# Attention statistics by selection matmuls instead of a trip through memory, with a new order at the heads' boundaries and at the end of attention

### Which function is being tuned?

```python
# per group g, in streams of stride dil: nk = 128 keys back from each query
s = q @ k.T * HD ** -0.5 + bias             # masked to the band
m = max(s); p = exp(s - m); den = sum(p); o = p @ v / den; lse = m + log(den)
alpha = softmax(stack(lse_0, lse_1, lse_2)) # over the groups, per token and head
att_out = sum_g alpha_g * o_g
# the 4 new tokens: the same, one query each, keys gathered from the cache at the group's stride
```

### What does the change do?

The statistics no longer go through memory. VectorE spreads them over columns with 0/1 masks (dve_spread), two or three float32 matmuls with 0/1 matrices (a new input, pm) bring them to the other order (pe_gather), and the weights go back in the same way (pe_weights, dve_weights). With LAG 5 instead of 7 the values' products come two steps earlier. For head 3 VectorE scales the probabilities instead of GpSimd, and ScalarE copies the transposed ones out of PSUM (act_turned). The new tokens' products are made inside their own head, and their softmax within the last steps of attention instead of behind them. The load of head 2's projection weights is issued at step 24 instead of 20; retention's weights 2 and 3 at step 80, 4 and 5 at step 88. At the end of attention the new tokens' statistics come at step 92, and retention's first rotations later.

```diff
-    LAG = 7
+    LAG = 5
...
-    NEW_AT = [20 * h + 28 + 6 * g for h in range(4) for g in range(3)]
+    NEW_AT = [20 * h + (21 if h == 0 else 10) + 3 * g for h in range(4) for g in range(3)]
...
-        for i, it in enumerate((("kc1", h), ("smA", h), ("kc0", h), ("smQ", h))):
+        for i, it in enumerate((("smA", h), ("smQ", h), ("kc1", h), ("kc0", h))):
...
-    EARLY = {80: (0, 0), 82: (0, 1), 85: (1, 0), 87: (1, 1)}
-    EARLY_ADD = {80: (0, 0), 82: (0, 1), 90: (1, 0), 92: (1, 1)}
+    EARLY = {81: (0, 0), 83: (0, 1), 88: (1, 0), 90: (1, 1)}
+    ROPE = {85: (0, 0), 87: (0, 1), 93: (1, 0), 95: (1, 1)}
...
-    def pe_stats(h):
-        b = gbank(("lsp", h), ("lst", h))
-        pe.wait_ge(*at("exp", 20 * h + 19))
-        T.transpose(out=ps[0:64, b, 0:128], in_=stat[h % 2][:, 0:64], identity=identf).then_inc(*pe_tr("lsp", h))
+    def pe_gather(h):
+        b = gbank(("gth", h), ("own", h))
+        pe.wait_ge(*at("pm"))
+        pe.wait_ge(*at("ex", h))
+        for i in range(2):
+            T.matmul(ps[:, b, 16 * i:16 * (i + 1)], lhsT=ex0[:, 128 * i:128 * (i + 1)], rhs=in16, start=True, stop=True)
+        T.matmul(ps[:, b, 32:160], lhsT=to_wide, rhs=ex1, start=True, stop=True).then_inc(*pe_tr("gth", h))
 
     def pe_weights(h):
-        b = gbank(("wp", h), ("w", h))
-        pe.wait_ge(*at("wsi", h))
-        T.transpose(out=ps[:, b, 0:32], in_=wT, identity=identf[0:32, 0:32]).then_inc(*pe_tr("wp", h))
+        b = gbank(("wp", h), ("wx", h))
+        pe.wait_ge(*at("ey", h))
+        T.matmul(ps[:, b, 0:16], lhsT=ey0, rhs=by8, start=True, stop=True)
+        T.matmul(ps[:, b, 16:80], lhsT=to_four, rhs=ey1, start=True, stop=True).then_inc(*pe_tr("wp", h))
...
+            if s == 80:
+                pe_gather(3)
...
+            if s == 92:
+                pe_new_stats()
+            if s == 97:
+                pe_new_probs()
...
-            if s % 20 == 18 and s < NU:
-                pe_stats(s // 20)
-            if s % 20 == 5 and 20 < s < 100:
+            if s in (20, 40, 60):
+                pe_gather(s // 20 - 1)
+            if s % 20 == 2 and 20 < s < 100:
...
+    def act_turned(h, x_):
+        u = 20 * h + x_
+        n = segs(u)[1]
+        act.wait_ge(*at("pt", u))
+        if x_ >= 2:
+            act.wait_ge(*at("pv", u - 2))
+        else:
+            act.wait_ge(*at("pv", 20 * (h - 1) + 14 + x_))
+        A.copy(out=pT[x_ % 2][:, 0:n], in_=bankbf(turn_bank(u))[:, 0:n]).then_inc(*act_pt("pte", u))
+        if x_ < 4:
+            act.wait_ge(*at("av", h - 1, 3))
+            A.copy(out=pTw[:, 512 * x_:512 * (x_ + 1)], in_=bankbf(turn_bank(u))[:, 512:1024]).then_inc(*act_pt("pte", u + 16))
...
+    def dve_spread(h):
+        st = stat[h % 2]
+        dve.wait_ge(*at("pm"))
+        dve.wait_ge(*at("exp", 20 * h + 19))
+        dve.wait_ge(*at("kvo", "kc0", h))
+        V.tensor_tensor(out=ex0.rearrange("p (m j) -> p m j", j=8), in0=st[:, 0:32].unsqueeze(2).broadcast_to([128, 32, 8]),
+                        in1=by16.unsqueeze(1).broadcast_to([128, 32, 8]), op=ALU.mult)
+        V.tensor_tensor(out=ex1.rearrange("p (m i r) -> p m i r", i=4, r=4),
+                        in0=st[:, 32:64].rearrange("p (m r) -> p m r", r=4).unsqueeze(2).broadcast_to([128, 8, 4, 4]),
+                        in1=in4.unsqueeze(1).unsqueeze(3).broadcast_to([128, 8, 4, 4]), op=ALU.mult).then_inc(*dve_cmb("ex", h))
...
     def dve_merge1(h):
         nm2 = stat[h % 2][:, 64:80]
-        dve.wait_ge(*at("lsi", h))
-        V.tensor_tensor(out=nat(Nm), in0=nat(ml[:, 0:16]), in1=byr(ml[:, 32:48]), op=ALU.min).then_inc(*dve_cmb("n1", h))
+        b = bank_of["gth", h]
+        dve.wait_ge(*at("gth", h))
+        V.tensor_copy(out=ml[:, 0:32], in_=ps[:, b, 0:32])
+        V.tensor_tensor(out=own.rearrange("p (s c a) -> p s a c", s=2, a=4),
+                        in0=ps[:, b, 32:160].rearrange("p (s a c) -> p s a c", s=2, a=4),
+                        in1=by32.unsqueeze(1).unsqueeze(3).broadcast_to([128, 2, 4, 16]), op=ALU.mult).then_inc(*dve_cmb("own", h))
+        dve.wait_ge(*at("own", h))
+        V.tensor_tensor(out=Nm, in0=ml[:, 0:16], in1=nm2, op=ALU.min)
+        V.tensor_reduce(out=ml[:, 32:64], in_=own.rearrange("p (m a) -> p m a", a=4), axis=AX.X, op=ALU.add).then_inc(*dve_cmb("n1", h))
         dve.wait_ge(*at("n1", h))
-        V.tensor_tensor(out=Nm, in0=Nm, in1=nm2, op=ALU.min).then_inc(*dve_cmb("n2", h))
+        V.tensor_tensor(out=Nm, in0=Nm, in1=ml[:, 32:48], op=ALU.min).then_inc(*dve_cmb("n2", h))
         if h:
             dve.wait_ge(*at("w2", h - 1))
         dve.wait_ge(*at("n2", h))
-        V.tensor_tensor(out=dd[:, 0:16], in0=Nm, in1=ml[:, 0:16], op=ALU.subtract)
-        V.tensor_tensor(out=nat(dd[:, 16:32]), in0=nat(Nm), in1=byr(ml[:, 32:48]), op=ALU.subtract)
+        V.tensor_tensor(out=dd[:, 0:32].rearrange("p (g t) -> p g t", g=2), in0=Nm.unsqueeze(1).broadcast_to([128, 2, 16]),
+                        in1=ml.rearrange("p (g s t) -> p g s t", g=2, s=2)[:, :, 0, :], op=ALU.subtract)
         V.tensor_tensor(out=dd[:, 32:48], in0=Nm, in1=nm2, op=ALU.subtract).then_inc(*dve_cmb("dd", h))
 
     def dve_merge2(h):
         dve.wait_ge(*at("ee", h))
-        V.tensor_tensor(out=dd[:, 0:16], in0=ee[:, 0:16], in1=ml[:, 16:32], op=ALU.mult)
-        V.tensor_tensor(out=nat(dd[:, 16:32]), in0=nat(ee[:, 16:32]), in1=byr(ml[:, 48:64]), op=ALU.mult)
+        V.tensor_tensor(out=dd[:, 0:32].rearrange("p (g t) -> p g t", g=2), in0=ee[:, 0:32].rearrange("p (g t) -> p g t", g=2),
+                        in1=ml.rearrange("p (g s t) -> p g s t", g=2, s=2)[:, :, 1, :], op=ALU.mult)
         V.tensor_tensor(out=dd[:, 32:48], in0=ee[:, 32:48], in1=stat[h % 2][:, 80:96], op=ALU.mult).then_inc(*dve_cmb("dw", h))
         dve.wait_ge(*at("dw", h))
         V.tensor_reduce(out=Nm, in_=dd.rearrange("p (g i) -> p i g", g=3), axis=AX.X, op=ALU.add).then_inc(*dve_cmb("dn_", h))
         dve.wait_ge(*at("dn_", h))
         V.reciprocal(out=Nm, in_=Nm).then_inc(*dve_cmb("rc", h))
-        dve.wait_ge(*at("rc", h))
-        V.tensor_tensor(out=ml[:, 0:16], in0=ee[:, 0:16], in1=Nm, op=ALU.mult)
-        V.tensor_tensor(out=byr(ml[:, 16:32]), in0=nat(ee[:, 16:32]), in1=nat(Nm), op=ALU.mult).then_inc(*dve_cmb("w01", h))
         if h:
             dve.wait_ge(*at("scl", 20 * (h - 1) + 19))
+        dve.wait_ge(*at("rc", h))
+        V.tensor_tensor(out=ml[:, 0:32].rearrange("p (g t) -> p g t", g=2), in0=ee[:, 0:32].rearrange("p (g t) -> p g t", g=2),
+                        in1=Nm.unsqueeze(1).broadcast_to([128, 2, 16]), op=ALU.mult)
         V.tensor_tensor(out=wst[:, 32:48], in0=ee[:, 32:48], in1=Nm, op=ALU.mult).then_inc(*dve_cmb("w2", h))
+        dve.wait_ge(*at("w2", h))
+        V.tensor_tensor(out=ey0.rearrange("p (j i) -> p j i", j=8), in0=ml[:, 0:16].unsqueeze(1).broadcast_to([128, 8, 16]),
+                        in1=in8.unsqueeze(2).broadcast_to([128, 8, 16]), op=ALU.mult)
+        V.tensor_tensor(out=ey1.rearrange("p (a c) -> p a c", a=4), in0=ml[:, 16:32].unsqueeze(1).broadcast_to([128, 4, 16]),
+                        in1=by32.unsqueeze(2).broadcast_to([128, 4, 16]), op=ALU.mult).then_inc(*dve_cmb("ey", h))
+
+    def dve_weights(h):
+        b = bank_of["wp", h]
+        dve.wait_ge(*at("wp", h))
+        if h:
+            dve.wait_ge(*at("scl", 20 * (h - 1) + 15))
+        V.tensor_copy(out=wst[:, 0:16], in_=ps[:, b, 0:16])
+        V.tensor_tensor(out=own[:, 0:64].rearrange("p (a r i) -> p a i r", a=4, i=4),
+                        in0=ps[:, b, 16:80].rearrange("p (a i r) -> p a i r", a=4, i=4),
+                        in1=in4.unsqueeze(1).unsqueeze(3).broadcast_to([128, 4, 4, 4]), op=ALU.mult).then_inc(*dve_cmb("wx", h))
+        dve.wait_ge(*at("wx", h))
+        V.tensor_reduce(out=wst[:, 16:32], in_=own[:, 0:64].rearrange("p (t i) -> p t i", i=4), axis=AX.X,
+                        op=ALU.add).then_inc(*dve_cmb("w", h))
+
+    def dve_scale(u):
+        g, _ = tiles(u)
+        dve.wait_ge(*at("exp", u))
+        dve.wait_ge(*at("w", u // 20))
+        for t, c, nk in segs(u)[0]:
+            p = probs(u)[:, c:c + nk]
+            ins = V.tensor_scalar(out=p, in0=p, scalar1=wst[:, 16 * g + t:16 * g + t + 1], scalar2=None, op0=ALU.mult)
+        ins.then_inc(*dve_scl("scl", u))
...
+            if s % 20 == 0 and 0 < s < 100:
+                dve_spread(s // 20 - 1)
+            if s == 82:
+                dve_merge2(3)
+            if s % 20 == 3 and 20 < s < 100:
+                dve_weights(s // 20 - 1)
+            h, x_ = value_step(s + 1)
+            if h == 3 and x_ < 16:
+                dve_scale(20 * h + x_)
+                if x_ < 4:
+                    dve_scale(20 * h + x_ + 16)
             h, x_ = value_step(s)
-            if h is not None and x_ < 16:
+            if h is not None and h < 3 and x_ < 16:
                 dve_turned(h, x_)
...
-                if s == NEW_AT[n] + 1:
+                if s == NEW_AT[n] + 2:
...
-        pool.wait_ge(*at("w2", h))
...
```

(105 more changed lines are left out.)

31 lines of the change are left out of this document (removed).

### Where does the old version spend its time?

The page is one execution under the profiler, slowest core; times in us unless marked ns, Lnnn a source line. Parts: engine busy times, 40 slices in busy tenths (PEclk is TensorE's granted clock), DMA queues, the critical chain, the costliest instruction groups (busy, mean ns, idle before and its releaser), DMA issues.

```text
span 1546.8 us, 26412 instructions; the slowest of 8 cores (1534.8 to 1546.8 us)
## 1 busy us (share of the span) xinstructions
PE 1433.9 (93%) x8887; PEld 766.6 (50%) x8887; DVE 826.5 (53%) x1537; ACT 582.7 (38%) x1273; POOL 296.2 (19%) x360
## 2 busy tenths in 40 slices
PE   5999996999649999998999999999999999999997
PEld 3445553565435544444555554554554454454443
DVE  2124435666664465555343436547656656656776
ACT  4554344565304556665222214430120121121564
POOL 2111214253362344453000001100000000000111
PEclk9999998999969999999999999999999999999999
DMA  9552242431372224113512033549999999930122
GB/s 217 129 103 83 96 84 51 75 74 40 71 148 78 65 63 106 35 36 90 123 41 42 1 80 124 107 86 191 153 168 181 159 167 184 160 91 33 57 81 82
DMA packets 60186, 152.91 MB, mean 99 GB/s; under 512 B 14164, under 2 KB 35801, under 8 KB 54936
## 3 DMA queue, kind: packets, MB, share of 16 engines
q0 software_dynamic: 8352, 43.52, 17.7%
q10 hardware_dynamic: 1540, 44.00, 14.4%
q1 hardware_dynamic: 50164, 63.71, 14.0%
HBM read 173.70 MB, written 65.01 MB: 154 GB/s over the span
## 4 chain that ended last, share of the span: by engine, by line
PE 80%; DMA 7%; issue 4%; DVE 3%; ACT 3%; SPq 2%; POOL 1%; DVEq 0%; ACTq 0%; POOLq 0%
PE psum L288 73%; DMA smk<-ks 1%; DMA xu<-x 1%; DMA lscr<-stT 1%; PE psum L636 1%; SPq L1925 1%; ACT x2T L1276 1%; DMA xr<-x 1%; PE psum L816 1%; DMA ml<-lscr 1%; PE psum L689 1%; PE psum L723 1%; PE psum L763 1%; ACT jk L1266 1%; DVE sc L1363 0%
## 5 line engine op out<-in xcount | busy, mean ns | idle before, releaser
L288 PE MATMUL psum<-wm,rT 128*128 128x512 bf16 (+1 forms) x1088 | 240.6, 380 | 0.1
L288 PE MATMUL psum<-h2T,wm 128*128 128x411 bf16 (+1 forms) x1280 | 224.3, 337 | 1.1 <-ACT h2T L1232 1.1
L1609 DVE TENSOR_TENSOR xb<-psum,xb 128x512 f32<-128x512 f32 (+1 forms) x272 | 185.7, 689 | 45.0 <-DVE xb L1609 26.3
L1255 ACT ACTIVATE rl<-psum 128x411 f32<-128x411 f32 (+1 forms) x160 | 82.0, 513 | 317.5 <-PE psum L288 317.4
L288 PE MATMUL psum<-wr,hT 128*128 128x512 bf16 x768 | 186.9, 391 | 0.5 <-DVE rt L1675 0.5
L288 PEld LDWEIGHTS psum<-h2T,wm 128*128 128x128 bf16 x1280 | 123.9, 97 | 101.0 <-issue 3.7
L288 PEld LDWEIGHTS psum<-wm,rT 128*128 128x128 bf16 (+1 forms) x1088 | 104.5, 97 | 127.5 <-issue 5.5
L1618 DVE TENSOR_TENSOR rT<-psum,rl 128x411 bf16<-128x411 f32 (+1 forms) x160 | 93.6, 586 | 132.1 <-ACT rl L1255 132.1
L288 PE MATMUL psum<-hT,wqk 128*128 128x512 bf16 x640 | 154.1, 386 | 2.6 <-ACT q0T L1085 2.6
L288 PE MATMUL psum<-hT,t1w 128*128 128x411 bf16 (+1 forms) x640 | 119.2, 339 | 0.0
L288 PEld LDWEIGHTS psum<-wr,hT 128*128 128x128 bf16 x768 | 72.6, 101 | 79.9 <-issue 9.2
(11 more groups left out here) (212 smaller groups left out, 1973.4 us busy)
## 6 DMA issues: line engine op xcount, KB each, us to landing
ks<-ck ACTq DMA_DIRECT2D x16, 1023.5 KB, 29.6
vs<-cv ACTq DMA_DIRECT2D x16, 1023.5 KB, 25.2
wm<-w_up POOLq DMA_DIRECT2D x8, 1024.0 KB, 30.9
wm<-w_dn POOLq DMA_DIRECT2D x8, 1024.0 KB, 24.9
y<-xb SPq DMA_DIRECT2D x16, 512.0 KB, 2.6
kt<-rk SPq DMA_DIRECT2D x17, 432.0 KB, 3.2
xr<-x SPq DMA_DIRECT2D x14, 512.0 KB, 3.7
wr<-w_ret POOLq DMA_DIRECT2D x6, 1024.0 KB, 13.2
```

What stands on the lines that cost most here:

```text
L288: ins = T.matmul(out, lhsT=l, rhs=r, start=(i == 0), stop=(i == n - 1))
L1255: A.activation(out=rl[nu % 4][:, 0:w], in_=ps[:, nu % 4, 0:w], func=AF.Relu).then_inc(*act_up("rl", j, fi, bi))
L1609: V.tensor_tensor(out=xv, in0=ps[0:rows, bank_of["dn", j, t, hf], :], in1=xv, op=ALU.add).then_inc(*dve_dn("dadd", j, t, hf))
```

### How fast was the old version?

| what | us |
|---|---|
| the three runs | 1543.98, 1645.4, 1677.6 (median 1645.4) |
| the profiled execution | 1547.88 |
| its span, slowest core | 1546.8 (cores 1534.8 to 1546.8) |
| TensorE busy | 1433.9 (93%) |
| VectorE, ScalarE, GpSimd busy | 826.5, 582.7, 296.2 |

### What did the forecast say?

Around attention TensorE was taken as the bound, standing still for others at head 3's tail and head 1's start. Savings of 22 + 4 + 7 less 3 gave 30 us of about 1545: 1514 us, between 1498 and 1535.

### What happened to the run time?

The edit hardly moved the run time (-0.32%).

The changed kernel takes 1541.66 us in the median of 14 runs, the kernel before 1546.51 us in the median of 14; the ratio of comparable runs is 0.9968, with a 95% interval of 0.9955 to 0.998. (Runs in which the cores of one die are longer at a lower clock spread the single times up to 1780 us and are left out of the ratios and of all times that follow, with which the medians are 1540.1 and 1544.9 us.) So it is faster by 0.3%, about 5 us, where 30 us were forecast. The profiled execution, 1538.11 us with a span of 1536.6 us, is a rather good one, and that of before, 1547.88 us, a rather poor one: they differ by 9.8 us, twice what the medians do.

What follows compares the result with a forecast made beforehand.

Steps and rivals of the forecast that it cites:

- The tail, 26 us: Tail of head 3: 22 us saved of 32.6 us TensorE idle, and 4 us more for matmuls at the higher clock.
- a third, 11 us: Tail of head 3: a third of TensorE's 32.6 us idle kept for the chain of scaling, transposing and evicting.
- The way of the statistics: Tail of head 3: round trip through memory of 21.5 us cut to small products and VectorE operations, an estimated 6 us.
- The 4 us from the higher clock: Tail of head 3, where TensorE's granted clock falls to 0.57: matmuls at the higher clock save 4 us.
- Start of head 1: Next scores' 11.4 us wait for VectorE goes; a new wait for kc0's store costs 4 us; 7 us saved.
- last products away from GpSimd: Tail of head 3: scaling and last products leave GpSimd, as part of the 22 us saved there.
- The statistics in TensorE's own order: Each head: extra float32 products and VectorE's spreading cost about 3 us in all.
- The risk that was named: Head boundaries: statistics' matmuls, starved VectorE operations, 4 to 6 us in each of four heads, and colliding retention weights; 1550 us.

### Why was the prediction wrong?

The time was forecast at 1514 us, 30 us less than before, and came out 5 us less. The main cause: the end of attention gained 26 us, as forecast, but heads 1 to 3 in front of it became 15.7 us longer, where a gain of 4 us was forecast (7 us saved at the start of head 1, 3 us spent on the statistics). They became longer because GpSimd, which scales the probabilities for TensorE, stood up to 10 us at new tokens' products whose keys came late, because VectorE now waited for two stores where it had waited for the trip through memory, and because of the statistics' own products and the waits between them. With the first two taken away by edits, heads 1 to 3 took 182.4 us, against 197.4 in the changed kernel and 181.7 before.

- **The tail, 26 us: right in size.** From the last scores to retention it went from 69.5 to 43.3 us. TensorE's idle time there fell from 35.9 to 10.1 us; a third, 11 us, was forecast to stay. Its parts were less right. The way of the statistics, forecast at 6 us, took 10.1 us (420.99 to 431.1 us). The 4 us from the higher clock aren't seen: TensorE's busy time stayed at 33.6 us and the mean clock rose only from 0.71 to 0.77. With the scaling given back to GpSimd alone the tail was 46.0 us, so most of the gain isn't the change of engine. It belongs to the other edits there (no trip through memory, the new tokens' products made earlier, values two steps earlier), which no run separates.
- **Start of head 1, forecast 7 us saved: about 1 us saved.** The forecast took TensorE's wait for the trip through memory from the slowest core, 11.4 us; in the other seven it was 5.8 to 7.3 us. It went, and a wait for the stores of the last keys came (6.9 us in the slowest core), with VectorE waiting 4.2 us for the store of the first (kc1) and then 3.6 us for that of the second (kc0). Only the second was counted, at 4 us. In the mean of the eight cores TensorE's wait went from 7.3 to 6.3 us. The clock fell behind the new wait as it had behind the old. With places of their own for these statistics and keys, the units behind came 8 us earlier.
- **The step that failed: the forecast took "last products away from GpSimd" at the tail and put nothing for them where they go.** It charged the heads 3 us, for the statistics alone. The products stand in GpSimd's list between the units that it scales, and their keys were issued only four steps ahead. Where the keys came late (10 us of wait that ended at 259 us), the scaled probabilities came late, and TensorE waited 5.6 us. With the products four to five steps apart and their loads up to two steps earlier, head 1 went from 74.2 to 68.5 us and the time from a ratio of 0.9968 to 0.9912. That the values' products now follow five steps behind instead of seven leaves TensorE less slack for such a wait; no run tried the lag alone, so its share is open. It also moved some products of the values and their transposes out of the tail into heads 1 and 3, about 2 us, estimated from 20 more of them at 0.39 us for four.
- **The statistics in TensorE's own order, forecast with VectorE's spreading at 3 us for all heads: 4 to 6 us a head.** The float32 products went from 2.2 to 9.0 us in the run, and TensorE waits 2.4 to 2.6 us for VectorE between the two halves in each of heads 2 and 3. Behind that the granted clock fell, and its mean went from 1.00 to 0.97 and 0.93 in heads 2 and 3. With the statistics of heads 1 and 2 left out, heads 2 and 3 were 5.6 and 4.3 us shorter, and the time was 1526.8 instead of 1540.1 us. That is an upper bound, as VectorE's small operations for them were gone too.
- **The risk that was named**, 4 to 6 us lost in each of four heads by matmuls at the boundary, by VectorE's small operations starving beside GpSimd and by retention's weights colliding with the last products' loads, had the size of a head's loss right and the mechanism in part. VectorE's operations didn't starve: none of the 80 of the statistics ran beside a GpSimd operation in the slowest core, and the one that had taken 14.67 us took 0.18. The collision is there: the last product's keys were issued at 402.9 us and complete at 415.6, beside retention's weights from 404.8 to 419.1 us, with 9.1 us of wait on GpSimd and 2.0 us on TensorE behind it. This load stands at the same step as before; it is the product that was moved beside it. With the products further apart the last one's keys met the earlier retention weights too: in the slowest core they took 26 us, and TensorE waited 8.4 us behind them.
- **What single executions hide.** The lengths above are from one execution of each kernel, and by them the median core gained 14.3 us and the slowest 10.2. The mean of the eight cores over the changed kernel's twelve runs is 1531.1 us, 3.5 us more than in its profiled execution; that of the kernel before is 1537.1 us in three runs on one chip and 1539.6 in eleven on another, and 1541.0 in its profiled execution. So the cores gained 6 to 8.5 us and not 13, and the lengths flatter the change by about 5 us or more; in which stretch can't be said. The spread between cores isn't where the gain went: the slowest core stands 8.2 us above the mean after, and 6.9 and 8.2 us before.

With both losses of head 1 taken away (products further apart with earlier loads, and own places for the statistics and last keys), the kernel took 1522.85 and 1523.58 us, a ratio of 0.9825 (0.9775 to 0.9875). So most of the forecast's gain, 25 to 27 of 30 us, could be had from the change, and two details of its schedule held 1.4% of it back. What made the keys late can be read from the traces: in the eight cores of the changed kernel they were complete 4.6 to 8.7 us after the first issue (median 5.7) where no weights were loaded meanwhile, and 6.0 to 13.2 us after it (median 11.4) where a load of weights ran beside them. In four kernels with the same work in head 3 it was 62.0 to 68.3 us long, and in the longest one a product's keys took 17 us beside retention's first weights.

On the clock: the trace shows two levels, 1.2 and 2.4 GHz. In the changed kernel the lower one came at the 3.4 to 7.2 us wait at the start of head 1 in all eight cores, behind the 2.6 us wait at the start of head 2 in all eight, and behind the 2.4 us wait at the start of head 3 in six. With the statistics of heads 1 and 2 left out the 2.6 us wait was gone and head 2's mean clock 1.00 instead of 0.97. The Trainium skill, "TensorE: Matmul & The Clock Gate", section "HAM oscillation — how this bites in real kernels", describes a kernel in which TensorE waits 3 to 5 us for data again and again and starts each time at the lower clock. By that rule, the trace agrees for the start of head 1, and shows the same behind shorter waits, though not behind each: in the kernel with both losses taken away the wait in head 2 was 2.4 us, and in four of eight cores the clock stayed up.

### What carries over to other kernels?

Work that is moved off a bottleneck's tail is paid where it lands: read the list of the engine that gets it, and ask what stands behind it and how late its data may come. An engine that works through its list in order and feeds the critical engine should touch nothing whose transfer was issued less than the worst landing time before, which is the one beside the largest other loads (here up to 13 us instead of 6); a wider spacing with up to two more steps of lead was worth 0.6% here. When a wait is removed, look for the next thing that the same instruction waits for, through shared buffers above all: here the trip through memory hid two stores from the same buffer. And lengths of single stretches shift from kernel to kernel (own places for the statistics alone: head 1 7.4 us shorter, head 3 4 us longer; with the wider spacing 12.4 and 1.5 us shorter), so edits must also be tried together before one is judged. Last, a wait taken from the slowest core can be nearly twice that of the others, and two profiled executions can differ by twice what the kernels do.

### What did the runs show of the hardware?

A VectorE operation on 128x16 float32 values with two inputs lasted 14.67 us (14.66 to 15.28 us in the eight cores) while GpSimd ran scaling and other operations of 1 to 1.3 us one behind the other. The same operation took 0.18 us with GpSimd idle, and 0.67 and 1.28 us beside a single GpSimd operation, in the changed kernel and in that with the scaling given back to GpSimd. The Trainium skill, "SBUF — State Buffer", section "Who interferes with whom", says that a VectorE instruction with two inputs in SBUF contends with a GpSimd instruction that reads it, and that the loser blocks. The trace agrees in that both held here, but the blocked operation sat out some fourteen GpSimd instructions and not one. No run here separates the port from another cause.

The queries and keys of a product are 512 KB in pieces of 512 bytes: 256 KB of queries, 254 KB of cached keys in two transfers and one row of new keys, issued one behind the other. Beside 1280 KB of weights (issued at 243.2 us, landed at 256.5) they were complete 12.4 us after the first issue. Only 26 of that queue's 512-byte pieces moved from 247 to 253 us, and 354 from 254 to 256, when nearly all of the weights were through. With the weights loaded five steps later they were complete after 6.9 us, and GpSimd waited 3.7 us for them instead of 10. In the kernel before, the store of head 0's statistics, 32 KB, landed 14.1 us after its issue beside the same weights, and 1.8 us after it in the other three heads, so the 11.4 us wait for the trip through memory at the start of head 1 goes back to the same collision.
